# Gate and up of three feed-forwards: both parts of h in one matmul of 512 columns

## The edit

For layers 1, 2 and 3, the two matmuls of `whi` with `hH` and with `hL` become one of 512 columns over both parts, whose result lies in two parts of a bank of 512: the first 256 columns take high by high and low by high, the other 256 take high by low. Each gate or up product of one j then has two banks, out of three pairs in turn. ScalarE copies the second parts out of both banks, and VectorE adds the first parts to them; what followed reads the sum in SBUF. Modulation steps of the third feed-forward are placed anew: (2,5) and (3,1) over halves 8 to 40, and (3,0), (3,2), (3,3) over halves 40 to 62, which are nearly all in the down product. The gate row of layer 1's feed-forward is turned behind its up products, no longer at the boundary before gate, and its way through memory starts during the down product.

```diff
-    _spread([(2, 5), (3, 1), (3, 0), (3, 2), (3, 3)], halves(START["ffn", 2] + 8, START["ffn", 2] + 64))
+    _spread([(2, 5), (3, 1)], halves(START["ffn", 2] + 8, START["ffn", 2] + 40))
+    _spread([(3, 0), (3, 2), (3, 3)], halves(START["ffn", 2] + 40, START["ffn", 2] + 62))
...
-            ((1, 2), ("q", 1, 3, 0), ("k", 1, 3, 0)), ((1, 5), ("gate", 1, 7, 0), ("gate", 1, 9, 0)),
+            ((1, 2), ("q", 1, 3, 0), ("k", 1, 3, 0)), ((1, 5), ("down", 1, 14), ("down", 1, 18)),
...
+        PARTED = (1, 2, 3)
+        PARTED_BANKS = (5, 0, 2)
+
+        def parted_bank(j, up):
+
+            return PARTED_BANKS[(2 * j + up) % 3]
+
+        def parted_count(l, j):
+
+            return 11 * (l - PARTED[0]) + j
+
+        def high_part(b):
+
+            return mat[:, b:b + 2, 0:256]
+
+        def low_part(b):
+
+            return mat[:, b:b + 2, 256:512]
+
+        def row_bank(l, p):
+
+            return bank(4) if l in PARTED and p == 5 else bank(6)
         CTX_BANK = (5, 7, 4, 6)
 
...
+        def parted_step(o, wh, wl, k):
+
+            if k == 0:
+                pe.matmul(two(o), wh, hHL[:, :, k, :], start=True, stop=False)
+                return pe.matmul(o[:, 0:256], wl, hH[:, k, :], start=False, stop=False)
+            pe.matmul(o[:, 0:256], wl, hH[:, k, :], start=False, stop=False)
+            return pe.matmul(two(o), wh, hHL[:, :, k, :], start=False, stop=(k == KT - 1))
+
+        def parted_boundary(first, b, ahead):
+
+            for late in range(2):
+                for i in range(2):
+                    n = first + i
+                    if late == 0:
+                        pe.wait_ge(s_lo, n + 1)
+                    wh, wl = (w.rearrange("p (k n) -> p k n", k=8) for w in split_weights(n))
+                    for k in range(4 * late, 4 * late + 4):
+                        if i == 0 and k % 2 == 0:
+                            pe.wait_ge(s_hl, max(HL[ahead, t, k // 2] for t in range(2)))
+                        m = parted_step(bank(b + i), wh[:, k, :], wl[:, k, :], k)
+                    if late:
+                        m.then_inc(s_half, 1)
+
+        def parted_product(first, b):
+
+            for i in range(2):
+                n = first + i
+                pe.wait_ge(s_lo, n + 1)
+                wh, wl = (w.rearrange("p (k n) -> p k n", k=8) for w in split_weights(n))
+                for k in range(KT):
+                    m = parted_step(bank(b + i), wh[:, k, :], wl[:, k, :], k)
+                m.then_inc(s_half, 1)
...
                 tensor_boundary(2 * l + 1)
                 for j in range(11):
-                    if j > 0 and l < 2:
+                    if l in PARTED:
+                        if j >= 2:
+                            pe.wait_ge(s_usum, parted_count(l, j - 2) + 1)
+                        if j == 0:
+                            parted_boundary(HALF["gate", l, j, 0], parted_bank(j, 0), 2 * l + 1)
+                        else:
+                            parted_product(HALF["gate", l, j, 0], parted_bank(j, 0))
+                        if j > 0:
+                            pe.wait_ge(s_gsum, parted_count(l, j - 1) + 1)
+                        parted_product(HALF["up", l, j, 0], parted_bank(j, 1))
+                        continue
+                    if j > 0:
                         pe.wait_ge(s_gconv, 2 * (11 * l + j))
-                    elif j > 0:
-                        pe.wait_ge(s_silu, 11 * l + j)
                     if j == 0:
                         boundary_product(HALF["gate", l, j, 0], 4, 2 * l + 1)
                     else:
@@ -787,9 +853,10 @@
                         pe.wait_ge(s_al, 11 * l + k // 2 + 1)
                     if k == 0:
                         pe.wait_ge(s_row, ROW[2 * l + 1, "b11"])
-
-                if l != 1:
-                    gate_row(l, 5)
+                    if k == 0 and l in PARTED:
+                        pe.wait_ge(s_gsum if t else s_usum, parted_count(l, 10 if t else 9) + 1)
+
+                gate_row(l, 5)
...
+        def gate_low(j):
+            return two(tmp[:, 3 + j % 2, :])
+
+        def up_low(j):
+            return two(tmp[:, 5 + j % 2, :])
+
+        def scalar_parted(l, j):
+
+            i, y = parted_count(l, j), tmp[:, j % 3, :]
+            if i >= 2:
+                act.wait_ge(s_gsum, i - 1)
+            if l < 2 and j >= 2:
+                act.wait_ge(s_gconv, 2 * (11 * l + j - 1))
+            act.activation(gate_low(j), low_part(parted_bank(j, 0)), ACT.Copy).then_inc(s_glow, 1)
+            hi(1)
+            act.wait_ge(s_gsum, i + 1)
+            if l < 2:
+                if j >= 3:
+                    act.wait_ge(s_al, 11 * l + j - 2)
+                for n in range(2):
+                    bias, w2 = (sm[:, SM[name][0] + 2 * j + n:SM[name][0] + 2 * j + n + 1] for name in (f"bc{l}", f"wc{l}2"))
+                    m = act.activation(y[:, 256 * n:256 * n + 256], gate_low(j)[:, n], ACT.Identity, bias=bias, scale=w2)
+                m.then_inc(s_gate, 1)
+                act.wait_ge(s_gconv, 2 * (11 * l + j) + 2)
+            act.activation(y, y, ACT.Silu).then_inc(s_silu, 1)
+            hi(1)
+            act.wait_ge(s_half, HALF["up", l, j, 1] + 1)
+            if i >= 2:
+                act.wait_ge(s_mul, 11 * l + j - 1)
+            act.activation(up_low(j), low_part(parted_bank(j, 1)), ACT.Copy).then_inc(s_ulow, 1)
+            act.wait_ge(s_mul, 11 * l + j + 1)
+            act.activation(aH[:, 2 * j:2 * j + 2, :], two(y), ACT.Copy).then_inc(s_ah, 1)
+            hi(1)
...
             for j in range(11):
                 y, g = two(tmp[:, j % 3, :]), two(bank(4))
                 lo(1)
+                if l in PARTED:
+                    i = parted_count(l, j)
+                    dve.wait_ge(s_glow, i + 1)
+                    if j >= 3 and l >= 2:
+                        dve.wait_ge(s_al, 11 * l + j - 2)
+                    dve.tensor_tensor(out=gate_low(j) if l < 2 else y, in0=high_part(parted_bank(j, 0)), in1=gate_low(j),
+                                      op=ALU.add).then_inc(s_gsum, 1)
+                    lo(1)
                 if l < 2:
+                    if l in PARTED:
+                        g = gate_low(j)
+                        dve.wait_ge(s_gsum, i + 1)
                     dve.wait_ge(s_gate, 11 * l + j + 1)
                     for back in (1, 0):
                         w = [sm[:, SM[f"wc{l}{back}"][0] + 2 * j + n:SM[f"wc{l}{back}"][0] + 2 * j + n + 1] for n in range(2)]
@@ -2174,10 +2282,17 @@
                             m = dve.scalar_tensor_tensor(out=y[:, n, at:256], in0=g[:, n, 0:256 - at], scalar=w[n],
                                                          in1=y[:, n, at:256], op0=ALU.mult, op1=ALU.add)
                         m.then_inc(s_gconv, 1)
-                lo(2)
-                dve.wait_ge(s_half, HALF["up", l, j, 1] + 1)
+                lo(1 if l in PARTED else 2)
+                if l in PARTED:
+                    u = up_low(j)
+                    dve.wait_ge(s_ulow, i + 1)
+                    dve.tensor_tensor(out=u, in0=high_part(parted_bank(j, 1)), in1=u, op=ALU.add).then_inc(s_usum, 1)
+                    dve.wait_ge(s_usum, i + 1)
+                else:
+                    dve.wait_ge(s_half, HALF["up", l, j, 1] + 1)
+                    u = two(bank(7))
                 dve.wait_ge(s_silu, 11 * l + j + 1)
-                dve.tensor_tensor(out=y, in0=two(bank(7)), in1=y, op=ALU.mult).then_inc(s_mul, 1)
+                dve.tensor_tensor(out=y, in0=u, in1=y, op=ALU.mult).then_inc(s_mul, 1)
                 dve.wait_ge(s_ah, 11 * l + j + 1)
                 dve.tensor_tensor(out=aL[:, 2 * j:2 * j + 2, :], in0=y, in1=aH[:, 2 * j:2 * j + 2, :].bitcast(f32),
                                   op=ALU.subtract).then_inc(s_al, 1)
```

More of the change, by code:

```diff
@@ L319, in build @@
             "s_gate", "s_gconv", "s_silu", "s_mul", "s_ah", "s_al"))
+        s_glow, s_gsum, s_ulow, s_usum = (sem(n) for n in ("s_glow", "s_gsum", "s_ulow", "s_usum"))
         aH, aL = aHL[:, 0], aHL[:, 1]
@@ L605, in gate_row @@
             pe.wait_ge(s_mod, FIN_AT[l, p, rows_of(l, p)[0]])
-            pe.transpose(bank(6)[0:8, 0:P], modc[:, 6 * l + p, :], ident[:, :]).then_inc(s_gate_row, 1)
+            pe.transpose(row_bank(l, p)[0:8, 0:P], modc[:, 6 * l + p, :], ident[:, :]).then_inc(s_gate_row, 1)
         def boundary_product(first, b, ahead):
@@ L699, in tensor_boundary @@
             transposes(b, 0, 2, 3)
-            if b == 3:
-                gate_row(1, 5)
             if b == 6:
@@ L1151, in gate_taken @@
                 act.wait_ge(s_gate_out, 16 * gate)
-            act.activation(grow[:, :], bank(6)[0:8, 0:P], ACT.Copy).then_inc(s_take, 1)
+            act.activation(grow[:, :], row_bank(l, p)[0:8, 0:P], ACT.Copy).then_inc(s_take, 1)
         def scalar_pair(b, t, *pairs):
@@ L1236, in scalar_boundary @@
                 scalar_high(b, 1, p)
-            if b == 3:
-                gate_taken(1, 5)
             if b == 6:
```

(15 more changed lines are left out.)

## The computation

```python
def swiglu(h, w_gate_up, w_down):          # layers 2 and 3
    g, u = jnp.split(h @ w_gate_up, 2, axis=-1)
    return (jax.nn.silu(g) * u) @ w_down
# layers 0 and 1: silu(dwconv(h @ w_ffn_gate, w_conv) + b_conv) * (h @ w_ffn_up), then @ w_ffn_down
# beside them: mod = silu(c) @ ada_w + ada_b, six rows (shift, scale, gate, twice) for each layer
```

## The kernel as it stood

| | |
|---|---|
| median of 3 runs | 1370.82 us (1366.45 to 1371.36) |
| span of the profiled execution | 1366.9 us |
| TensorE matmul busy | 1304.3 us (95%) |
| TensorE weight load busy | 1174.0 us (86%) |
| VectorE busy | 1053.7 us (77%) |
| ScalarE busy | 745.9 us (55%) |
| read from memory | 317.51 MB, 233 GB/s over the span |
| chain that ended last | PE 75%, DVE 13%, ACT 5%, issue 3%, DMA 3% |

### One profiled run, no edit

The page is one execution under the profiler, slowest core; times in us unless marked ns, Lnnn a source line. Parts: engine busy times, 40 slices in busy tenths (PEclk is TensorE's granted clock), DMA queues, the critical chain, the costliest instruction groups (busy, mean ns, idle before and its releaser), DMA issues.

```text
span 1366.9 us, 21925 instructions
## 1 busy us (share of the span) xinstructions
PE 1304.3 (95%) x8728; PEld 1174.0 (86%) x8728; DVE 1053.7 (77%) x1647; ACT 745.9 (55%) x1286; POOL 44.9 (3%) x74
## 2 busy tenths in 40 slices
PE   4999899999999889999989999899999899999998
PEld 3998799998798689997777776699998899899987
DVE  6887788887868788879887886788887787766643
ACT  4655845553756575554575666754453644644441
POOL 0022000000024000000000000000000000000000
PEclk9999999999999999999999999999999999999999
DMA  9966577689577544667834442178889376347550
GB/s 376 371 240 226 187 295 284 264 292 373 192 292 282 186 155 176 258 246 277 322 124 167 157 149 98 62 279 336 305 299 365 134 288 242 143 181 286 210 209 36
DMA packets 46742, 320.03 MB, mean 234 GB/s; under 512 B 5216, under 2 KB 5808, under 8 KB 9648
## 3 DMA queue, kind: packets, MB, share of 16 engines
q1 hardware_dynamic: 46640, 318.63, 62.1%
HBM read 317.51 MB, written 1.10 MB: 233 GB/s over the span
## 4 chain that ended last, share of the span: by engine, by line
PE 75%; DVE 13%; ACT 5%; issue 3%; DMA 3%; SPq 0%; POOL 0%; ACTq 0%; DVEq 0%
PE mat L635 12%; PE mat L637 12%; PE mat L636 12%; PE mat L673 8%; PE mat L675 8%; PE mat L677 7%; DVE wlo L1627 5%; ACT whi L1143 2%; DVE raw L1654 2%; PE mat L1032 2%; PE mat L1034 2%; PE mat L1033 2%; DVE tmp L2174 1%; PE mat L903 1%; PE mat L1093 1%
## 5 line engine op out<-in xcount | busy, mean ns | idle before, releaser
L1627 DVE TENSOR_TENSOR wlo<-raw,whi 128x1024 fp32r<-128x1024 f32 x393 | 475.9, 1224 | 172.7 <-ACT whi L1143 171.1
L1143 ACT ACTIVATE whi<-raw 128x1024 fp32r<-128x1024 f32 x393 | 406.6, 1052 | 213.1 <-DMA raw<-in_down 55.4
L635 PE MATMUL mat<-hHL,whi 128*128 128x256 f32 x1752 | 499.5, 285 | 3.4 <-DVE tmp L2174 3.4
L636 PE MATMUL mat<-hHL,whi 128*128 128x256 f32 x1752 | 496.7, 283 | 0.0
L637 PE MATMUL mat<-hHL,wlo 128*128 128x256 f32 x1752 | 496.6, 283 | 0.0
L635 PEld LDWEIGHTS mat<-hHL,whi 128*128 128x128 f32 x1752 | 336.6, 192 | 8.2 <-DVE tmp L2174 4.9
L636 PEld LDWEIGHTS mat<-hHL,whi 128*128 128x128 f32 x1752 | 336.6, 192 | 0.1
L637 PEld LDWEIGHTS mat<-hHL,wlo 128*128 128x128 f32 x1752 | 336.6, 192 | 0.0
L1654 DVE SCALAR_TENSOR_TENSOR raw<-raw,cB 128x1024 f32<-128x1024 f32 x180 | 218.5, 1223 | 8.1 <-DMA raw<-in_mod 8.1
L673 PE MATMUL mat<-whi,aHL 128*128 128x512 f32 x352 | 113.3, 392 | 1.8 <-DVE wlo L1627 1.7
L675 PE MATMUL mat<-wlo,aHL 128*128 128x512 f32 x352 | 112.5, 390 | 0.0
(11 more groups left out here) (223 smaller groups left out, 1627.9 us busy)
## 6 DMA issues: line engine op xcount, KB each, us to landing
raw<-in_mod SPq DMA_DIRECT2D x89, 1024.0 KB, 5.8
raw<-in_qkv SPq DMA_DIRECT2D x46, 1024.0 KB, 6.9
raw<-in_gate SPq DMA_DIRECT2D x44, 1024.0 KB, 4.9
raw<-in_up SPq DMA_DIRECT2D x44, 1024.0 KB, 5.3
raw<-in_down SPq DMA_DIRECT2D x44, 1024.0 KB, 5.1
raw<-in_wo SPq DMA_DIRECT2D x16, 1024.0 KB, 5.1
begin<-in_mod SPq DMA_DIRECT2D x6, 1024.0 KB, 17.1
gtb<-gates SPq DMA_DIRECT2D x8, 512.0 KB, 6.8
```

Of the source, the lines that this page charges most:

```text
L635: pe.matmul(o, wh[:, k, :], hH[:, k, :], start=(k == 0), stop=False)
L636: pe.matmul(o, wh[:, k, :], hL[:, k, :], start=False, stop=False)
L1143: act.activation(whi[:, n % NSPL, :], raw[:, f % NRAW, 1024 * h:1024 * h + 1024], ACT.Copy).then_inc(s_hi, 1)
L1627: dve.tensor_tensor(out=wlo[:, n % NSPL, :], in0=raw[:, f % NRAW, 1024 * h:1024 * h + 1024], in1=whi[:, n % NSPL, :].bitcast(f32), op=ALU. ...
```

## A guess before measuring

TensorE was taken as the limit where the change acts. With -4.4 us in the last feed-forward, -2.5 in the third and +1 besides, about -6 us of 1370.8 gave 1365 us, range 1354 to 1378.

## Measured

The kernel now needs 1.8% more time.

The kernel takes 1394.55 us (median of 4 runs, 1392.07 to 1395.81), beside 1368.95 us for the kernel before. The ratio is 1.0183, with a 95% interval of 1.0163 to 1.0203: slower by 1.8%, and above the range of the prediction. The profiled execution has a span of 1393.9 us.

A forecast was written before the change was run, and what follows sets the result against it.

The forecast's parts named there:

- The saving on TensorE: Gate and up, three feed-forwards: a step of k falls from 0.359 to 0.346 us, 1056 steps, about 13 us, 4.4 us each.
- The step that failed: Second feed-forward: with 1.3 us more VectorE needs 11.5 us or more, TensorE 11.1; no gain, 0 to +3 us.
- the down product behind it: Down product of the second feed-forward: two modulation rows already keep VectorE on the chain of waits; no separate size given.
- way to the other side: VectorE falls behind 1 us per j in the second feed-forward, loads starve the third's down product 8 us; about 1382 us.
- The third feed-forward: Down product there: 24 modulation steps over 22 halves need 400 GB/s of loads; half the gain may go, leaving -2.5 us.
- The last feed-forward: VectorE, busy 50 of 80 us, gets 13 to 15 us of sums; the gain should stay, -4.4 us.
- The later gate row: Gate row turned later in the second feed-forward: said to be off the path, with no time counted.
- the forecast gain of 6 us: Whole kernel: -4.4 - 2.5 + 1, about -6 us of 1370.8; faster was given 0.46.

## Afterwards

### Why the prediction was wrong

The forecast was 1365 us, a small gain: some 13 us less for TensorE over three feed-forwards, kept in the last, half lost in the third, and all but balanced in the second by two more sums for VectorE. The kernel before took 1368.95 us and the changed one 1394.55 us, 1.0183 times as long.

**The main cause.** In the second feed-forward VectorE and ScalarE had become one chain that needs 13.93 us for each j (one of eleven blocks of gate and up), where TensorE needs 32 x 0.346 = 11.1 us. Before the change VectorE needed 10.86 us there, under TensorE's 11.5. Two things were added: two sums of 128x512 for 1.31 us, and a wait of 1.65 us, in which VectorE had done the convolution and ScalarE, which had waited 4.03 us for that convolution, first made silu and then the rounded weights that VectorE wanted. ScalarE had this order before too; but VectorE then had a low part of the weights (1.14 us), and often a modulation step, to make behind the convolution, and waited 0 us in the period of 10.86 us and 0.52 us in four without such a step. The change moved that low part ahead of the convolution. Both were measured apart and together (the two runs with short sums are one execution each):

| second feed-forward | period of a j, us | gate and up | down | kernel, us |
|---|---|---|---|---|
| as changed | 13.93 | 142.6 | 77.6 | 1394.55 |
| rounding put ahead of the wait for the convolution | 12.34 | 128.5 | 74.1 | 1378.0 |
| sums over 32 of 512 columns, the rest left out | 12.95 | 133.2 | 73.8 | 1382.85 |
| both | 11.35 | 124.7 | 68.1 | 1366.33 |
| this feed-forward computed as before the change | | 128.0 | 62.6 | 1366.85 |
| kernel before the change | 10.86 | 128.6 | 63.4 | 1368.95 |

The place of one of ScalarE's roundings alone is worth 16.6 us of the 25.6 us lost. The period falls by 1.59 us with it, by 0.98 us with the short sums and by 2.58 us with both: the parts add, as they do in one chain. With both, TensorE was busy for all of a window of 70 us in gate and up.

**The saving on TensorE was right.** A step of k was said to fall from 0.359 to 0.346 us by dropping the fixed part of one matmul. It takes 0.347 us, and gate and up of the last feed-forward fell from 127.5 to 123.8 us, where 4.4 us less was forecast. The Trainium skill, in "TensorE: Matmul & The Clock Gate", section "Wait — 56ns, not 53.3ns?", gives a fixed part of about 2.5 ns for each of a row of back-to-back matmuls, by which the change would have saved an estimated 1056 x 2.5 ns = 2.6 us in all. These traces, in which each matmul has a weight load of its own, do not agree: a step fell by 12 ns with one matmul less, and the measurement decides.

**The step that failed: the second feed-forward.** VectorE's need there was put at "11.5 us or more" for each j, just TensorE's period before, and the cost at "0 to +3 us". It was added up from 9.5 us of busy time (74.1 of 90 us), 0.7 us of waiting and 1.3 us of sums. The sums were right, at 1.31 us. The mistakes are three. First, no new wait was counted: VectorE's new order of instructions was not read against ScalarE's and the waits in it. The low part that VectorE used to make behind the convolution, while ScalarE made silu and the next rounding, now stands ahead of the convolution; the diff shows this, and VectorE waits 1.65 us there. The Trainium skill says in "TensorE: Matmul & The Clock Gate", section "Architectural detail: the array is 16× 32×32, not 1× 128×128", that ScalarE and VectorE take their queues strictly in order; the trace agrees: a rounding stood behind a wait of 4.03 us that it had no part in. Second, the rest was undersized too. A busy share averages over periods with and without a modulation step, and a second wait of 0.26 us was left out: a period with such a step took 10.86 us before, and takes 12.34 us with the sums and without the new wait. That is 0.8 us over 11.5 for each j, some 9 us. Third, the down product behind it was named as a place where VectorE is on the chain of waits, but was given no price. A lag of VectorE is carried into the down product: 6.0 us of waiting for the last gate sum, whose banks the down product needs, 4.7 us more of waits for the low parts of the weights, and 3.7 us more of busy time for the same matmuls, some 2 us of it because the granted clock had fallen to the level of 1.2 GHz during the first wait. The down product took 77.6 us, against 63.4 us before. The forecast's way to the other side had named VectorE's lag in the second feed-forward, but sized it at 1 us for each j, and its time of 1382 us was still 12.6 us too low.

**The third feed-forward.** The forecast was that half of the gain would go, to loads in the down product at 400 GB/s. Gate and up gained 3.4 us and the down product lost 4.1 us, so that nothing was left: the direction was right, but not by the way that was forecast. The loads ran at 352 GB/s, and in the changed kernel TensorE waited in that down product for no weights. It waited 2.2 us for VectorE's last gate sum, whose banks the second half of the tokens takes, and was busy 2.0 us longer, with a granted clock of 0.66 over 5 us behind the wait. With the second feed-forward in its old form the same down product took 65.5 us, against 60.1 us before the change, 3.1 us of it that wait and 1.4 us waits for low parts of the weights. With the modulation steps back in their old places besides, it took 67.0 us, with a wait of 4.4 us for the last gate sum and none for weights; so the new places are not what costs the time. With the banks chosen so that the wait for the sum is gone, it took 71.7 us, but that edit held ScalarE for 4.3 us in another place. So the traces say where the time goes, and it stays open how much would come back if only the wait for the sum were gone.

**What was right besides.** The last feed-forward kept its gain, as VectorE had room (busy 60.7 of 80 us, up from 50.2). The later gate row is off the path: with the second feed-forward computed in the old way but its gate row still late, that layer takes 128.0 + 62.6 us, against 128.6 + 63.4 before. In that run the rest of the change stands, and the ratio to the kernel before is 0.9987 (0.9972 to 1.0002): no difference that can be measured, so that even without the loss in the second feed-forward the forecast gain of 6 us is not reached.

### What to carry to other kernels

When a change moves work between engines, write each in-order engine's instructions for one period in a row, with the waits in their places, and look for what one engine needs from the other right behind a wait that the other must serve first, and for work that used to cover such a wait and has been moved ahead of it: the cost is not in any busy share. Time saved on the limiting engine is only worth the distance to the next limit, which here was 0.6 us of an 11.5 us period before anything was added. A lag that an engine builds up in one stage has to be followed into the next stage, down to who must free the banks that it starts with.

### What the runs showed of the hardware

A matmul of 256 columns starts each 0.120 us and one of 512 each 0.227 us at full clock, in these fp32 products with a new weight load for every matmul. The 256 columns more cost 0.107 us, so that some 12 ns of either do not depend on the columns, and a step in which two matmuls of 256 became one of 512 fell by 12 ns.

In the course of one wait of 6.0 us TensorE's granted clock fell, and its mean over the 7 us from there, 638 to 645, was 0.54, though the matmuls ran again from 640.1. A wait of 2.2 us in the third down product was followed by a mean of 0.66 over 5 us, but with the second feed-forward in its old form a wait of 3.1 us in the same place was not: the mean granted clock over that down product was 1.00. So a wait of the limiting engine can cost more than its own length, and in these runs its length alone does not tell whether it does.
